# Staging the scaled output matrix in SG, EI and E instead of XU, with its eight products spread over VectorE's iteration

### Which function is being tuned?

```python
mod = silu(c) @ w_ada + b_ada
shift, scale, gate = split(mod, 3)                 # one row for each sequence
h = rmsnorm(x, norm_g) * (1 + scale) + shift       # becomes HT
z = h @ w_in                                       # u | v | ga | q | f | i | gb
a_out = u * (Wm @ layernorm(v) + b_sp) * silu(ga)  # MIXA
o = hgrn2_chunkwise(silu(q), k, i, log_f, S0)      # states ST, masks ATT
b_out = rmsnorm(o, gnorm_g) * silu(gb)             # MIXB
x = x + gate * (concat(a_out, b_out) @ w_out)
y = rmsnorm(x, g_final) * (1 + scale_f) + shift_f
```

### What was edited?

The blocks of w_out are staged in four slots (two halves of SG, then EI, then E), and the gate in the memory of MIXB. The loads of blocks 0 and 1 and of the gate are queued at the end of iterations 4, 8 and 12, and the others in the next iteration. The eight products stand between the statistics, the state updates, the masks of the scores and the modulations of the next input, which keep the place that they have in the other iterations. ScalarE and VectorE wait for the products before they write SG, EI and E again. In all iterations the fourth final scaling (dve_fin 3) stands behind the last mask (dve_att 3) and not ahead of it.

```diff
--- before.py
+++ after.py
@@ -223,10 +223,10 @@
 
     def wout_slot(sq, k):
 
-        return X[:, k % 4, :] if sq == 0 else flat(XU[:, 2 * (k % 3):2 * (k % 3) + 2, :]) if sq < NSEQ else WOSF[k % 6]
+        return X[:, k % 4, :] if sq == 0 else flat((SG[:, 0:2, :], SG[:, 2:4, :], EI[:], E[:])[k % 4]) if sq < NSEQ else WOSF[k % 6]
 
     def wout_ring(sq):
-        return 4 if sq == 0 else 3 if sq < NSEQ else 6
+        return 4 if sq < NSEQ else 6
 
     wout_order = [k % wout_ring(sq) for sq in range(NSEQ + 1) for k in range(8)]
 
@@ -242,7 +242,7 @@
         return 32 * p + 32
 
     def gate_of(sq):
-        return SHF[:] if sq == 0 else flat(E[:])
+        return SHF[:] if sq == 0 else flat(MIXB[:]).bitcast(F32)
 
 
 
@@ -656,6 +656,8 @@
         T = GR[g].T
         if g > 0:
             act.wait_ge(s_mixa.sem, s_mixa.at(g - 1, cg))
+        if g > 1 and g % 4 == 1 and cg % 2 == 0:
+            act.wait_ge(s_wog.sem, 8 * (g // 4) + 5 + cg // 2)
         nc.scalar.activation(SG[:, cg, 0:T], bank_of["ga", g, cg][:, 0:T], AF.Silu)._wait_ge(s_ga.sem, s_ga.at(g, cg)).then_inc(s_sg.sem, 1)
 
     def act_vh(act, g):
@@ -686,6 +688,8 @@
             return
         T, j = GR[g].T, h % 2
         act.wait_ge(s_th.sem, s_th.at(g, h))
+        if g > 1 and g % 4 == 1 and h == 0:
+            act.wait_ge(s_wog.sem, 8 * (g // 4) + 7)
         if h >= 2:
             act.wait_ge(s_ki.sem, s_ki.at(g, h - 2))
         elif g > 0:
@@ -745,12 +749,10 @@
         g, p, q = it, it - 1, it - 2
         for t in range(4):
             act_sq2(act, q, t)
-        late = it % 4 == 1 and it > 1
         act_f(act, g, 0)
         act_vh(act, g)
         for h in (1, 2, 3):
-            if not late:
-                act_sq(act, g + 1, h - 1)
+            act_sq(act, g + 1, h - 1)
             act_f(act, g, h)
         act_cast_f(act, it, 1)
         for h in range(4):
@@ -764,17 +766,11 @@
                 act_cast_f(act, it, 7)
         act_cast_f(act, it, 9)
         act_ga(act, g, 0)
-        if not late:
-            act_sq(act, g + 1, 3)
+        act_sq(act, g + 1, 3)
         act_ga(act, g, 1)
         act_cast_f(act, it, 11)
-        if late:
-            act_sq(act, g + 1, 0)
-            act_sq(act, g + 1, 1)
         act_ga(act, g, 2)
         act_ga(act, g, 3)
-        if late:
-            act_sq(act, g + 1, 2)
         act_ln(act, g, 0)
         act_ln(act, g, 1)
         act_kk(act, g, 0)
@@ -1093,6 +1087,8 @@
             g0, h0 = (g, h - 2) if h >= 2 else (g - 1, h + 2)
             dve.wait_ge(s_qd.sem, s_qd.at(g0, h0))
             dve.wait_ge(s_dec.sem, s_dec.at(g0, h0))
+        if g > 1 and g % 4 == 1 and h == 0:
+            dve.wait_ge(s_wog.sem, 8 * (g // 4) + 8)
         nc.vector.tensor_tensor_scan(E[:, j, 0:T], (BMS if c.smp else BM)[:, 0:T], EI[:, j, 0:T], 0.0, ALU.mult, ALU.add)._wait_ge(
             s_ln.sem, s_ln.at(g, h)).then_inc(s_e.sem, 1)
 
@@ -1140,54 +1136,46 @@
         for t in range(4):
             if t == 3:
                 dve_fin(dve, q, 0)
+                dve_wout(dve, sq, 0)
             dve_bn(dve, g, t)
+        dve_wout(dve, sq, 1)
         dve_nb(dve, g)
         dve_cast_w(dve, it, 2)
-        late = sq >= 0
-        if late:
-            dve_wout(dve, sq, 0)
-            dve_wout(dve, sq, 1)
         for n in range(4):
             dve_st(dve, p, n)
             if n == 1:
                 dve_fin(dve, q, 1)
+                dve_wout(dve, sq, 2)
             if n == 3:
+                dve_wout(dve, sq, 3)
                 dve_fin(dve, q, 2)
-            if late:
-                dve_wout(dve, sq, 2 + n)
         dve_cast_f(dve, it, 0)
-        if late:
-            dve_st(dve, p, 4)
-            dve_wout(dve, sq, 6)
-            dve_st(dve, p, 5)
-            dve_wout(dve, sq, 7)
-            dve_st(dve, p, 6)
-            dve_st(dve, p, 7)
-        else:
-            dve_xm(dve, g + 1, 0)
-            dve_st(dve, p, 4)
-            dve_h(dve, g + 1, 0)
-            dve_cast_f(dve, it, 2)
-            dve_st(dve, p, 5)
-            dve_xm(dve, g + 1, 1)
-            dve_cast_w(dve, it, 3)
-            dve_st(dve, p, 6)
-            dve_h(dve, g + 1, 1)
-            dve_cast_f(dve, it, 4)
-            dve_modr(dve, it, 0)
-            dve_st(dve, p, 7)
+        dve_xm(dve, g + 1, 0)
+        dve_st(dve, p, 4)
+        dve_wout(dve, sq, 4)
+        dve_h(dve, g + 1, 0)
+        dve_cast_f(dve, it, 2)
+        dve_st(dve, p, 5)
+        dve_xm(dve, g + 1, 1)
+        dve_cast_w(dve, it, 3)
+        dve_st(dve, p, 6)
+        dve_wout(dve, sq, 5)
+        dve_h(dve, g + 1, 1)
+        dve_cast_f(dve, it, 4)
+        dve_modr(dve, it, 0)
+        dve_st(dve, p, 7)
         dve_att(dve, p, 0)
-        if not late:
-            dve_xm(dve, g + 1, 2)
+        dve_xm(dve, g + 1, 2)
         dve_cast_f(dve, it, 6)
         dve_att(dve, p, 1)
-        if not late:
-            dve_h(dve, g + 1, 2)
+        dve_wout(dve, sq, 6)
         dve_att(dve, p, 2)
-        dve_fin(dve, q, 3)
+        dve_h(dve, g + 1, 2)
         dve_cast_f(dve, it, 8)
         dve_cast_w(dve, it, 4)
         dve_att(dve, p, 3)
+        dve_fin(dve, q, 3)
+        dve_wout(dve, sq, 7)
         dve_modr(dve, it, 1)
         dve_cast_f(dve, it, 10)
         dve_modr(dve, it, 2)
@@ -1206,22 +1194,15 @@
         dve_rn(dve, p, 1)
         dve_u(dve, g, 3)
         dve_sp(dve, g, 3)
-        if late:
-            for t in (0, 1):
-                dve_xm(dve, g + 1, t)
-                dve_h(dve, g + 1, t)
         dve_rn(dve, p, 2)
         dve_rn(dve, p, 3)
         for k in range(8):
             dve_wout(dve, 0 if it == 1 else -1, k)
-        dve_xm(dve, g + 1, 2 if late else 3)
-        dve_h(dve, g + 1, 2 if late else 3)
+        dve_xm(dve, g + 1, 3)
+        dve_h(dve, g + 1, 3)
         dve_scan(dve, g, 2)
         for i in range(4):
             dve_xr(dve, p, i)
-        if late:
-            dve_xm(dve, g + 1, 3)
-            dve_h(dve, g + 1, 3)
         dve_scan(dve, g, 3)
         for i in range(4, 8):
             dve_xr(dve, p, i)
@@ -1396,8 +1376,7 @@
         for n in range(3):
             pool_sbf(pool, p, n)
         pool_y(pool, q, 0)
-        if not late:
-            pool_rstd(pool, g + 1, 0)
+        pool_rstd(pool, g + 1, 0)
         pool_cast_w(pool, it, 3)
         for n in range(3, 8):
             pool_sbf(pool, p, n)
@@ -1405,12 +1384,9 @@
         pool_cast_w(pool, it, 4)
         pool_y(pool, q, 1)
         pool_y(pool, q, 2)
-        if not late:
-            pool_rstd(pool, g + 1, 1)
+        pool_rstd(pool, g + 1, 1)
         pool_y(pool, q, 3)
         pool_cast_w(pool, it, 5)
-        if late:
-            pool_rstd(pool, g + 1, 0)
         pool_mixa(pool, g, 0)
         pool_mixa(pool, g, 1)
         pool_cast_w(pool, it, 6)
@@ -1583,8 +1557,7 @@
 
     def sp_gate(sp, sq):
         if sq > 0:
-            sp.wait_ge(s_qd.sem, s_qd.done(4 * sq))
-            sp.wait_ge(s_dec.sem, s_dec.done(4 * sq))
+            sp.wait_ge(s_out.sem, s_out.done(4 * sq - 1))
         sp.dma_start(out=gate_of(sq), in_=modscr[sq:sq + 1, 0, :].partition_broadcast(128)).then_inc(d_gate.sem, 16)
 
     def sp_wout(sp, sq, k):
@@ -1593,9 +1566,13 @@
         elif k >= wout_ring(sq):
             sp.wait_ge(s_wos.sem, k - wout_ring(sq) + 1)
         elif 0 < sq < NSEQ:
-            sp.wait_ge(d_ht[k].sem, d_ht[k].done(4 * sq + 1))
             if k == 0:
-                sp.wait_ge(d_ht[3].sem, d_ht[3].done(4 * sq + 1))
+                sp.wait_ge(s_mixa.sem, s_mixa.done(4 * sq))
+            if k == 2:
+                sp.wait_ge(s_ki.sem, s_ki.done(4 * sq))
+            if k == 3:
+                sp.wait_ge(s_qd.sem, s_qd.done(4 * sq))
+                sp.wait_ge(s_dec.sem, s_dec.done(4 * sq))
         sp.dma_start(out=wout_slot(sq, k), in_=w_out[k * 128:(k + 1) * 128, :]).then_inc(d_wo[wout_order[8 * sq + k]].sem, 16)
 
     def sp_program(sp):
@@ -1655,33 +1632,34 @@
         sp_ht(sp, 2)
         for it in range(2, NP):
             g, p, q = it, it - 1, it - 2
-            late = it % 4 == 1
+            sq = it // 4 if it % 4 == 1 else 0
             sp_kt(sp, p)
             if g % 4 == 3:
                 sp_gb(sp, g // 4 + 1)
-            if late:
-                for k in range(3):
-                    sp_wout(sp, g // 4, k)
-                sp_gate(sp, g // 4)
-                for k in range(3, 8):
-                    sp_wout(sp, g // 4, k)
-                for t in (2, 0, 1):
-                    sp.wait_ge(s_wog.sem, 8 * (g // 4) + (7, 8, 6)[t])
-                    sp_xn(sp, g + 1, t)
-            else:
-                for t in range(4):
-                    sp_xn(sp, g + 1, t)
+            if sq:
+                sp_wout(sp, sq, 2)
+            for t in range(3):
+                sp_xn(sp, g + 1, t)
+                if sq and t < 2:
+                    sp_wout(sp, sq, 3 + t)
+            if sq:
+                for k in range(5, 8):
+                    sp_wout(sp, sq, k)
```

(8 more changed lines are left out.)

### Where does the old version spend its time?

One profiled execution on the slowest core, in us unless ns is written; L12 is line 12 of the kernel. 1 busy time (PEld: TensorE's weight loads), 2 busy tenths in 40 slices (PEclk: granted clock), 3 DMA queues, 4 the chain that ended last, 5 costly groups with the idle time before them and its releaser, 6 DMA issues.

```text
span 1398.8 us, 21478 instructions; the slowest of 8 cores (1378.2 to 1398.8 us)
## 1 busy us (share of the span) xinstructions
PE 1206.2 (86%) x6786; PEld 559.1 (40%) x6786; DVE 995.5 (71%) x1459; ACT 736.8 (53%) x1261; POOL 765.5 (55%) x565
## 2 busy tenths in 40 slices
PE   2488976999999988999999989999999899997631
PEld 0133323354545443444444444444444435454310
DVE  1554536697979679878787887878788779776624
ACT  3035435456565645474747365656564655654521
POOL 0126403375757475757575756666676756555623
PEclk9587777899999999999999999999999999999766
DMA  9785474645434563344426652435256453231362
GB/s 290 233 279 153 144 233 139 178 135 122 136 91 143 127 221 90 107 117 140 122 90 146 212 155 68 158 98 157 71 168 173 151 135 136 65 121 31 119 170 82
DMA packets 157730, 199.64 MB, mean 143 GB/s; under 512 B 107306, under 2 KB 111402, under 8 KB 156596
## 3 DMA queue, kind: packets, MB, share of 16 engines
q1 hardware_dynamic: 157308, 197.16, 47.5%
q10 hardware_dynamic: 312, 1.10, 0.3%
HBM read 137.35 MB, written 35.45 MB: 124 GB/s over the span
## 4 chain that ended last, share of the span: by engine, by line
PE 37%; issue 20%; DVE 16%; POOL 13%; DMA 9%; ACT 3%; SPq 1%; DVEq 0%; POOLq 0%; ACTq 0%
PE bank L271 37%; POOL QD L1375 5%; POOL KI L1373 3%; DMA WOG<-w_ada 2%; DVE MIXB L1106 2%; DVE ST L1062 2%; DVE KT L1105 2%; DMA X<-w_adaf 2%; DMA E<-modscr 2%; DVE XU L976 2%; DVE E L1096 1%; DVE XU L968 1%; DVE WOG L1010 1%; POOL MIXA L1362 1%; DVE KI L1082 1%
## 5 line engine op out<-in xcount | busy, mean ns | idle before, releaser
L271 PE MATMUL bank<-HT,Win 128*128 128x512 bf16 (+1 forms) x2720 | 615.8, 380 | 38.3 <-ACT VH L669 15.1
L271 PEld LDWEIGHTS bank<-HT,Win 128*128 128x128 bf16 x2720 | 253.2, 101 | 333.5 <-issue 93.9
L271 PE MATMUL bank<-Win,HT 128*128 128x512 bf16 (+1 forms) x1040 | 244.6, 390 | 19.4 <-DMA HT<-XU 17.6
L1341 POOL TENSOR_TENSOR SBF<-ST,DEC 128x512 bf16<-128x512 f32 x124 | 198.6, 1605 | 73.4 <-DVE ST L1062 58.8
L1322 POOL TENSOR_TENSOR X<-X,SHF 128x1024 f32<-128x1024 f32 x64 | 172.3, 2706 | 7.8 <-DVE X L1020 7.8
L1062 DVE SCALAR_TENSOR_TENSOR ST<-ST,DEC,bank 128x128 f32<-128x128 f32 x496 | 138.4, 338 | 39.9 <-PE bank L271 30.8
L1362 POOL TENSOR_TENSOR MIXA<-SG,KI 128x512 bf16<-128x512 f32 (+1 forms) x68 | 98.8, 1455 | 120.2 <-DVE KI L1082 120.2
L271 PE MATMUL bank<-WOG,MIXA 128*128 128x512 bf16 x512 | 133.9, 401 | 29.2 <-DVE WOG L1010 12.9
L271 PEld LDWEIGHTS bank<-Win,HT 128*128 128x128 bf16 (+1 forms) x1040 | 102.2, 100 | 139.5 <-issue 40.1
L1373 POOL TENSOR_TENSOR KI<-TH,EI 128x512 bf16<-128x512 f32 (+1 forms) x68 | 94.1, 1384 | 110.3 <-ACT EI L708 106.9
L271 PE MATMUL bank<-WOG,MIXB 128*128 128x512 bf16 x512 | 127.9, 389 | 0.0
(11 more groups left out here) (142 smaller groups left out, 1509.8 us busy)
## 6 DMA issues: line engine op xcount, KB each, us to landing
X<-xp SPq DMA_DIRECT2D x64, 512.0 KB, 6.1
yp<-X SPq DMA_DIRECT2D x64, 512.0 KB, 3.8
XU<-xp SPq DMA_DIRECT2D x63, 512.0 KB, 5.1
XU<-w_out SPq DMA_DIRECT2D x24, 512.0 KB, 4.5
X<-w_ada SPq DMA_DIRECT2D x8, 1024.0 KB, 8.9
X<-w_adaf SPq DMA_DIRECT2D x8, 1024.0 KB, 7.4
X<-w_in SPq DMA_DIRECT2D x6, 1024.0 KB, 15.0
WOG<-w_in SPq DMA_DIRECT2D x5, 1024.0 KB, 14.5
```

The costliest lines, as they stand in the source:

```text
L271: return nc.tensor.matmul(out, lhsT, rhs, start=start, stop=True, skip_group_check=True)
L1341: nc.gpsimd.tensor_tensor(SBF[:, n, :, :], S[:], dec.unsqueeze(2).broadcast_to([128, 4, 128]), ALU.mult).then_inc(s_sbf.sem, 1)
```

### How fast was the old version?

| | us |
|---|---|
| median of 3 runs | 1399.34 (1399.01 to 1403.22) |
| the profiled execution | 1400.38 |
| its span, slowest core | 1398.8 |
| TensorE busy in it | 1206.2 (86%) |
| VectorE busy | 995.5 (71%) |
| GpSimd busy | 765.5 (55%) |
| ScalarE busy | 736.8 (53%) |
| cores, shortest and longest span | 1378.2, 1398.8 |

### What did the forecast say?

TensorE was taken to bound the kernel; of 39 us excess in three late iterations and those behind, 15 stay and 24 go: 1399.3 - 24 = 1375 us, 8 in 10 between 1364 and 1391.

### What happened to the run time?

New time over old: 0.9887, so faster.

The kernel went from 1399.17 us (median of 4 runs, 1393.51 to 1403.22) to 1382.89 us (4 runs, 1380.24 to 1385.57): 16.3 us less, ratio 0.9887 with a 95% interval of 0.9845 to 0.9928.

What follows compares the result with a forecast made beforehand.

Steps and rivals of the forecast that it cites:

- modulations behind the products with U make TensorE wait: Late iterations: the next input's four modulations, moved behind U's products, delay the output's operand; TensorE waits 3.62 us between output matmuls.
- The excess of the six iterations over 69.5 us: Three iterations scaling an output matrix and the three behind them: about 29 + 10 = 39 us too long.
- The split of the gain: Late iterations and those behind: 3 x 5 = 15 of the 39 us stay, 24 go.
- would keep 1 of its 3.4 us: Iteration behind each late one: of its 3.4 us excess, 1 us was to stay after the change.
- each late iteration keeps 4 us: Iterations scaling an output matrix: 4 us of excess was to stay in each after the change.
- The states and V: Late iterations: state updates 4 to 7 about 0.5 to 2.5 us behind TensorE's need; normalised V's bias adds 1 us.
- Spread products fit into 69.5 us on paper: VectorE, busy 56.83 us in the undisturbed iteration and 64.00 in the late one, has room for the spread products.
- The move of the fourth final scaling: Final scaling placed behind the last mask: swaps two instructions with slack on both sides, about zero in the other iterations.
- The feared way to be slower: Queued loads hold the next group's input, E and EI hold logarithm and scan: three iterations 3 us later, 1408 us; slower 0.06.

### Why was the prediction right in direction and too large in size?

The main cause of the measured gain is that the modulations of the next input stand in their usual place again, among the state updates, in the three iterations that scale an output matrix (5, 9 and 13, the late ones). With only these and what feeds them put back behind VectorE's products with U, and the staging and the spread products kept, the stretch of iterations 2 to 15 took 1011.0 us, against 997.9 in the changed kernel and 1012.5 before: 13.1 of 14.6 us. Of the 13.1, 11.1 lie in the iterations behind the late ones.

- Forecast: 24 us less, 1375 us, in a range of 1364 to 1391, faster. Measured: 1382.9 us, 16.3 less. The direction and the range held, and so did the mechanism that modulations behind the products with U make TensorE wait; the gain was a third smaller.
- The excess of the six iterations over 69.5 us was put at 39 us. It is 38.4 (the sum of their means in the kernel before, 455.4, less six times 69.5). That step held, with some luck: it was read on one core, where the first late iteration takes 81.6 us and the mean of eight is 79.3, and the other two were put lower than they are.
- The split of the gain was wrong, and two errors partly cancelled. Late iterations were to give 17 of the 24 us and gave 4.8; the iterations behind them were to give 7 and gave 9.9.
- It was said that the iteration behind a late one would keep 1 of its 3.4 us. It keeps 0.4 once and nothing twice. As the trace of the kernel before shows it, the fourth modulation stood ahead of the fourth scan; the scan came late, ScalarE's squares of X began 1.8 us into the iteration, V came late, and TensorE waited 2.70 us and then ran 16 matmuls in 5.14 us and not 3.61. That is the whole excess of 3.4 us.
- The step that failed is "each late iteration keeps 4 us". They keep 7.4, 8.0 and 7.9 us: 23.3 us kept, not 12. Several things are in the difference (iteration 5 of core 6). The states and V were counted as up to 2.5 and 1 us, and TensorE waited 1.67 + 1.48 us for the states and 1.20 more for V. Its wait of 1.59 us for ScalarE's squares of the heads was not counted at all, nor 0.43 + 0.28 us for VectorE near the end of its products with U. The 1.59 us come from ScalarE's list: between two gates it squares the next group's fourth input and writes the unused result over memory that the third input's sum has to free, and the seventh product stood ahead of that sum. With this product moved behind the sum the wait was gone, and the late iterations took 75.9, 76.6 and 75.9 us; up to 0.6 us of that can be VectorE's own, as its sum and product stood beside GpSimd's sum for a shorter time. And in 15 of 24 late iterations (three on each of eight cores) the clock was low behind the wait for V, all of them in 9 and 13, which are 0.5 to 0.6 us longer than 5.
- "Spread products fit into 69.5 us on paper" was the thought behind that term. VectorE had 12.7 us idle in an undisturbed iteration before the change (13.3 after it), but idle time between waits isn't free time. In the changed kernel VectorE works 11.4 us more in iteration 5 than in iteration 4 (67.69 against 56.25), and the iteration is 7.4 us longer, so only 4 us went into gaps. With the products cut to 8 columns the late iterations took 70.5 to 70.9 us instead of 76.9 to 77.5. The work was undersized too: the eight products take 12.1 us and not eight times 1.2, and the 64.00 us of the late iteration before the change left out work that had slipped into the next one (58.20 us there against 56.83 undisturbed).
- Spreading alone was worth 3.9 us: with the products put back together and the modulations in their place, the stretch took 1001.8 us.
- The waits in a late iteration are one lag behind VectorE, which shows at different places. With the first two products moved behind the last statistics and the bias of V, the wait for V fell by 1.00 us, the waits for the states grew by 0.9, and iteration 5 took 77.0 us instead of 76.9.
- The move of the fourth final scaling was called about zero outside the late iterations, which holds: they are 69.5 us with and without it. In the late ones it costs 0.4 to 0.5 us at the same clock; with the scaling put back the stretch was 1.9 us shorter, a part of which is the clock's.
- The feared way to be slower, loads and staged blocks that hold the next input, the logarithm and the scan, didn't come about: with the products cut short and all these waits kept, at most 1.4 us was left in a late iteration.

### What carries over to other kernels?

When one iteration in four does extra work, read the iteration behind it too: here two thirds of the gain came from there, because a late chain at the end of one list became a late start, a wait and a lower clock in the next. Do not weigh extra work against an engine's idle sum: of 11.4 us more work on VectorE only 4 fitted into 13.3 us of idle time, and the rest made the iteration longer. And before placing an instruction, look in the program for another engine that stands still in its own order until what comes behind it is done, be it only to reuse memory: one product moved behind such a sum gave 3.3 us in three iterations, and two products moved from ahead of V's last statistics and bias, where TensorE's longest wait was, gave 0.6, since that wait came back at the next place.

### What did the runs show of the hardware?

The same wait was followed by either clock. On core 6 of the changed kernel TensorE waited 2.01 us for V in iterations 5 and 9; behind it 16 matmuls took 3.61 us in the one and 5.30 in the other. The windows behind the wait have a granted clock of 1.00, the upper level of 2.4 GHz, and of 0.68, a mixture of this level and the lower one of 1.2 GHz:

```profile
473.40:477.00 3.60, 3.58 (x18) 1.52 (x20) 3.60 (x6) 3.60 (x7) 3.28 (x3) 1.00 0.81 324
759.20:764.60 5.40, 5.33 (x20) 2.02 (x22) 3.42 (x6) 5.40 (x10) 5.08 (x3) 0.68 0.67 254
```

In the late iterations of eight cores, 24 in each run, the matmuls behind this wait were slow in 15 of 24 with about 2.0 us of wait (changed kernel), and in none of 24 with 1.01 us (the first two products behind V's last statistics and bias). In the kernel before, they were slow in all 24 behind the wait of 3.62 us for the output's operand. The Trainium skill, "Perfetto Trace Analysis", section "Matmul Optimizations", says that the matmul engine scales its power with its use and should get its matmuls back to back; the two windows agree, and show that one wait does not decide it.

What the lower clock costs depends on what TensorE meets next. Its 1.7 us cost iteration 9 of core 6 only 0.5, because the next wait for VectorE shrank from 1.67 to 0.46 us; on core 3, where that wait stayed at 1.55 us, the same iteration took 78.5 us, 1.6 more than at the upper level. In the run with 1.01 us, the clock was low behind a later wait of 2.37 us in 11 of 24 late iterations, and all took 77.0 to 77.1 us.

VectorE's wide instructions with two inputs from SBUF ran long where GpSimd ran its own wide sum. Around 499 us in the changed kernel, VectorE and then GpSimd:

```profile
499.65 2.76 DVE L1004 TENSOR_TENSOR WOG<-EI,MIXB 128x1024 bf16<-128x1024 f32 x1
...
505.86 1.21 DVE L1004 TENSOR_TENSOR WOG<-E,MIXB 128x1024 bf16<-128x1024 f32 x1
```

```profile
495.70 5.63 POOL L1303 TENSOR_TENSOR X<-X,SHF 128x1024 f32<-128x1024 f32 x2
```

A product of the same shape takes 2.76 us beside that sum and 1.21 without it. With the products cut to 8 columns, the one in this place took 1.70 us and the last one 0.15:

```profile
498.88 1.70 DVE L1005 TENSOR_TENSOR WOG<-EI,MIXB 128x8 bf16<-128x8 f32 x1
...
504.03 0.15 DVE L1005 TENSOR_TENSOR WOG<-E,MIXB 128x8 bf16<-128x8 f32 x1
```

The excess is 1.55 us for 1024 columns and for 8. So the product is not slowed in its work; it stands for a fixed time. Counted back from its end, its own 1.21 us begin at 501.20, about where the second of GpSimd's two sums ends (501.33 in the changed kernel); the short product's 0.15 begin at 500.43, and that sum ends at 500.56. The Trainium skill, "SBUF — State Buffer", section "Who interferes with whom", has it that only the port pair shared by these two engines causes contention, as an exclusive lock. The rows agree.
